# Computing the first gate tile inside the last block steps and running the gate section one column tile ahead

## The chip, the cores and the metric

The kernel runs on one core of one Trainium2 chip. The metric is the device time of one execution in microseconds (us). Before the change it is 1322.64 us, the median of three runs (1315.37 to 1325.59).

The engines are called as in the profile: PE (TensorE) multiplies matrices, PEld is its weight load, DVE (VectorE) and POOL (GpSimd) do element-wise work, ACT (ScalarE) activations and copies, and SP (SyncE) issues the DMAs. Each engine works through its own program in order, and the programs meet at semaphores.

## What is computed

One layer of a hybrid decoder trunk for 512 prompt tokens and 8 x 8 sample tokens, which share all weights. Those 576 tokens are the columns of every activation tile here. In the reference, cut to what this case touches:

```python
xn = rmsnorm(x, ln1_g)
qa, ka, va, pb, gates = jnp.split(xn @ w_in, SPLIT_IN, axis=-1)
y_a = attend(qa, ka, va) @ w_br_a              # prompt: block-sparse attention; sample: over a paged K/V cache
y_b = rwkv7_branch(pb, ...) @ w_br_b
g_a, g_b = jnp.split(jax.nn.sigmoid(gates), 2, axis=-1)
h = x + (g_a * y_a + g_b * y_b) @ w_o
u = rmsnorm(h, ln2_g) @ w_up                   # then conv, SiLU gate, w_down, residual, final norm
```

## The kernel before

The kernel is one program per engine, with the order of the work written out by hand. Its stages, with their place in the profiled execution, are the projections (to about 207 us), a loop of 68 block steps (to about 654 us), the gate section (to about 816 us), the output projection, the up projection with its convolution, and the down projection.

**Products.** Each large product is made of split operands: weights and activations are cut into a high part of type fp32r and a low part, and `split_product` (line 639, its matmuls on L642) adds high x high, high x low and low x high. A product of one 128-wide weight tile with 576 tokens over 8 k-tiles is 48 matmuls of 128x288 (3 parts x 2 token halves x 8). A weight tile comes by DMA into a buffer `wrg`, ACT copies its high part (`w_split`, L1192), which raises `w_hi`, and then POOL subtracts it for the low part (L1459) and raises `w_lo`, always in a fixed order of tiles. PE waits for `w_lo`.

**Block steps.** Step i handles one block of 256 cached keys of a pair of sample sequences; 17 steps make a pair, and the first of a pair takes the new keys instead. PE turns the exponentials of step i (`turn_step`, L1008), multiplies them with the values (`pv_step`, L1027), and makes the next step's logits (`qk_step`, L994). In between DVE takes a minimum (L1851) and sums (L1858), and ACT takes the exponential (L1286) and copies the turned tile (`pt_out`, L1313). The cache blocks come through a ring of three buffers of 2 MB, `kvring`; SP reads the page numbers from a table (L556), waits until the slot is free, and issues four DMAs (L563). Other work is fitted into the steps: the chunks of the RWKV branch and attention units (tables `CHUNK_AT`, `UNIT_AT`), and in steps 61 to 65 the group norm of that branch (`GN_AT`), which ends with `gn_out` on DVE (L2008, L2011) and uses the same PSUM banks as the gate products. ACT and DVE also make the high and low parts of the normalised input there (L1353, L2022).

**End of the pair.** After step 67 DVE finds the selected blocks (`compare`, `select`, L1866 to L1882), ACT exponentiates the weights (`weights`, L1299), DVE normalises (L1888 to L1894) and adds up 17 outputs (`combine`, L1904 to L1912). PE turns the sum (`out_turn`, L1035) and DVE puts it into the attention output `oa` (`o_rows`, L1921), which raises `sa_oo`.

**Gate section.** There are 8 column tiles c. For each, PE makes two gate products (s = 0, 1: 48 matmuls each, waiting for `w_lo` and for `ga_free[s]`), then two branch products (s = 3 from `yb`, s = 2 from `oa`: 24 matmuls each), and counts each in `ga_mm`. DVE scales the gate (`gate_out`, L2062), ACT takes the sigmoid (L1390), DVE multiplies with the branch product (L2082), adds and splits the sum for the output projection (L2086 to L2090, `m_done`). There is one buffer pair per gate weight (`wrg[0]`, `wrg[1]`) and one for the branch weights (`wrg[2]`); SP reloads each when its product is counted (L592, L594). For c = 0 the split of the branch weights, the copies of `yb` and `oa` into high parts (L1362, L1382) and their low parts on DVE (L2067, L2069) lie behind the last step.

Of the kernel before, what the change touches and what calls it, by code (L numbers as in the profile page):

```python
# [16 lines left out]
KT = D // P  # L17
# [241 lines left out]

def unit_of(u):  # L260

    return u // 4, u % 4


def build(nc, xin, kvcache, pages, s0t, sshift, sconv, pvec, consts, lora, w_in, w_br, w_o, w_up, w_down,
          yT, kT_out, v_out, vs_out, wkvp, tsh_out, conv_out, wkvs):
    ctx = ExitStack()
    with ctx:  # L268
# [54 lines left out]
        kvring = [view(a, 4, 2 * WA) for a in (4608, 8704, 17920)]  # L323
# [61 lines left out]
        g0 = view(9216, T)  # L385
        g1 = view(9216 + T, T)
# [133 lines left out]
        def _(e):  # L520
# [30 lines left out]
            e.wait_ge(p_tile, NR + NQ)  # L551

            def fill(f):
# [35 lines left out]
            for c in range(1, NG):  # L589
                for s in range(2):  # L590
                    e.wait_ge(ga_mm, c * 4 + (s - 3))
                    e.dma_start(wrg[s], tile_of(w_in, c + (26 + 8 * s))).then_inc(w_g[s], 16)  # L592
                e.wait_ge(ga_mm, c * 4)
                e.dma_start(wrg[2], tile_of(w_br, c)).then_inc(w_g[2], 16)  # L594

            for i in range(KT):
                if i in (1, 2, 3):
                    e.wait_ge(ga_mm, (0, 4 * NG - 3, 4 * NG - 2, 4 * NG)[i])
# [37 lines left out]
        def _(e):  # L636
# [454 lines left out]
            def end_work(i, part):  # L1091

                if (i, part) in GN_AT:
                    group_norm(GN_AT[i, part])

            qk_step(0)
            for i in range(STEPS):
                turn_step(i)
# [3 lines left out]
                chunk_stage(CHUNK_AT.get((i, 1)))  # L1102
                pv_step(i)
# [9 lines left out]
            def gates(c):  # L1113

                first = c == 0
                for s in range(2):
                    e.wait_ge(w_lo, c * 3 + (W_GATE + s + 1))
                    if first:
                        e.wait_ge(gn_out, s + 3)
                    else:  # L1120
                        e.wait_ge(ga_free[s], c)
                    project(halves_of(s), (wh[s], wlg[s]), (xh, xlg), KT, ga_mm, act_ready=xn_split(1) if first and not s else None)
                if first:
                    out_turn(PAIRS - 1)
                e.wait_ge(w_lo, c * 3 + (W_GATE + 3))
                for s, act in ((3, (ybh, ybl)), (2, (oah, oal))):
                    if first:
# [3 lines left out]
                    else:  # L1131
                        e.wait_ge(ga_free[s], c)
# [45 lines left out]
        def _(e):  # L1178
# [166 lines left out]
            def end_work(i, part):  # L1345
# [8 lines left out]
                if part == 2 and i in (STEPS - 3, STEPS - 2):  # L1354
                    e.wait_ge(gn_mm, 2 * HP + 1)
                    s = i - STEPS + 3
                    w_split(wh[s], wrg[s], w_g[s], 16)
                if part == 2 and i == STEPS - 1:
                    e.wait_ge(sa_pv, STEPS)
                    for hp in range(HP):  # L1360
                        e.wait_ge(gn_out, hp + 1)
                        e.activation(ybh[:, hp, :], yb[:, hp, :], ACT.Copy).then_inc(yb_hi, 1)  # L1362

# [17 lines left out]
            w_split(wh[2], wrg[2], w_g[2], 16)  # L1381
            e.activation(oah[:, :, 0:SEQ], oa[:, :, 0:SEQ], ACT.Copy).then_inc(oa_hi, 1)  # L1382

            def gates(c):

                for s, g in ((0, g0), (1, g1)):
                    if c and s == 0:
                        w_split(wh[2], wrg[2], w_g[2], c * 16 + 16)
                    e.wait_ge(ga_free[s], c + 1)
                    e.activation(g, g, ACT.Sigmoid).then_inc(ga_sig, 1)  # L1390
                    if c + 1 < NG:
                        w_split(wh[s], wrg[s], w_g[s], c * 16 + 32)

            for c in range(NG):
                gates(c)
# [832 lines left out]
```

## Time and profile before

| | us |
|---|---|
| median of three runs | 1322.64 |
| the profiled execution | 1318.78 |
| its span, first to last instruction | 1316.7 |
| PE busy in the span | 1212.2 |
| DVE, POOL, ACT busy | 628.0, 433.4, 409.8 |
| mean granted TensorE clock, as a share of full speed | 0.976 |

The profiled execution is 3.9 us below the median and 2.1 us longer than its span. In the timeline each row has the start in us from the span's start, the duration in us, engine, line, operation and operands, the count, and in brackets the idle time before it and what ended that. A row with a count covers several instructions, the duration then reaches from the first start to the last end. In the table by stretches, the columns are length, busy time and count of each engine, the granted clock of PE, the share of the DMA engines and GB/s.

### The profile page before, as it was taken

To read this page: it belongs to the slowest core of one execution; us is meant where nothing else is said; L and a number is where in the kernel's file an instruction comes from. 1 tells how busy PE (TensorE), PEld (TensorE's weight loads), DVE (VectorE), ACT (ScalarE), POOL (GpSimd) and SP (SyncE) were. 2 spreads that over 40 slices of the span, in tenths; PEclk is the share of its full clock that TensorE was granted. 3 is DMA by queue.
4 is the path that set the end of the run, shared out by engine and by line. 5 is a ranking of instruction groups with operands and counts; after the bars stand their busy time and mean duration, and the time that the engine had idled before them with its cause. 6 is when DMAs were issued, how large, how long until landed. Compare 5 with 4: busy or idle time off the path is not lost. (4 is left out here: it accounts for less than half of the span.)

```text
span 1316.7 us, 33244 instructions
## 1 busy us (share of the span) xinstructions
PE 1212.2 (92%) x14362; PEld 1105.5 (84%) x14362; DVE 628.0 (48%) x1066; ACT 409.8 (31%) x765; POOL 433.4 (33%) x299
## 2 busy tenths in 40 slices
PE   6999997998889888976789999989999999999995
PEld 6988996666766667654589999989999999999994
DVE  6467896444554654555662223234555544470003
ACT  5142331333334332223522222333344333342110
POOL 2333453001110111010123334625555555563440
PEclk9999999999999999998789999999999999999998
DMA  5221215997898789798312222221222222222211
GB/s 210 97 101 72 72 51 232 389 346 292 303 386 329 276 328 380 279 368 304 128 64 82 81 81 97 82 90 65 81 84 92 82 81 81 93 89 89 89 57 72
DMA packets 57252, 216.28 MB, mean 164 GB/s; under 512 B 6610, under 2 KB 6995, under 8 KB 56339
## 3 DMA queue, kind: packets, MB, share of 16 engines
q1 hardware_dynamic: 57106, 214.17, 44.2%
q8 instruction: 113, 1.85, 0.6%
q14 instruction: 33, 0.26, 0.1%
HBM read 207.78 MB, written 6.37 MB: 163 GB/s over the span
## 5 line engine op out<-in xcount | busy, mean ns | idle before, releaser
L642 PE MATMUL ps<-buffer_at 128*128 128x288 f32 (+2 forms) x5760 | 778.3, 298 | 9.9 <-POOL buffer_at L1459 5.0
L642 PEld LDWEIGHTS ps<-buffer_at 128*128 128x128 f32 x5760 | 774.1, 191 | 15.1 <-issue 9.2
L1459 POOL TENSOR_TENSOR buffer_at<-buffer_at 128x1024 fp32r<-128x1024 f32 (+1 forms) x118 | 331.1, 2807 | 359.5 <-ACT buffer_at L1192 358.9
L1192 ACT ACTIVATE buffer_at<-buffer_at 128x1024 fp32r<-128x1024 f32 (+1 forms) x118 | 128.9, 1095 | 288.1 <-PE ps L642 135.0
L1511 POOL TENSOR_TENSOR buffer_at<-buffer_at 128x256 f32<-128x256 f32 x45 | 40.3, 925 | 320.7 <-DVE buffer_at L1751 320.7
L2113 DVE TENSOR_TENSOR buffer_at<-ps,buffer_at 128x512 f32<-128x512 f32 x44 | 30.4, 692 | 126.1 <-PE ps L642 126.1
L1430 ACT ACTIVATE buffer_at<-buffer_at 128x592 f32<-128x592 f32 x44 | 38.8, 882 | 162.4 <-DVE buffer_at L2115 159.2
L1027 PE MATMUL ps<-buffer_at 128*32 128x128 f32 x2048 | 73.5, 282 | 8.4 <-issue 5.2
L1851 DVE TENSOR_REDUCE buffer_at<-ps 128x1 f32<-128x256 f32 (+1 forms) x68 | 28.0, 411 | 109.1 <-PE ps L994 108.9
L994 PE MATMUL ps<-buffer_at 128*32 128x256 f32 x1024 | 69.6, 384 | 5.5 <-DMA buffer_at<-in_kvcache 4.2
L1027 PEld LDWEIGHTS ps<-buffer_at 128*32 128x32 f32 x2048 | 54.4, 112 | 19.3 <-issue 11.5
L2157 DVE TENSOR_TENSOR buffer_at<-buffer_at,ps 128x576 f32<-128x576 f32 x8 | 6.0, 753 | 112.6 <-PE ps L642 112.6
L1286 ACT ACTIVATE buffer_at<-ps,buffer_at 128x256 f32<-128x256 f32 (+1 forms) x68 | 31.6, 465 | 87.3 <-DVE buffer_at L1851 87.3
L994 PEld LDWEIGHTS ps<-buffer_at 128*32 128x32 f32 x1024 | 33.6, 111 | 19.4 <-issue 9.7
L1294 ACT ACTIVATE buffer_at<-ps 128x128 f32<-128x128 f32 x68 | 18.9, 278 | 92.5 <-PE ps L1027 90.7
L1544 POOL COPY buffer_at<-buffer_at 128x18 f32<-128x18 f32 x44 | 23.5, 535 | 73.1 <-DVE buffer_at L2115 73.1
L2125 DVE SCALAR_TENSOR_TENSOR buffer_at<-buffer_at 128x592 f32<-128x592 f32 x44 | 36.7, 835 | 18.7 <-ACT buffer_at L1430 18.7
L835 PEld LDWEIGHTS ps<-buffer_at 64*64 64x64 f32 x1152 | 37.2, 138 | 8.9 <-issue 7.8
L1766 DVE TENSOR_TENSOR buffer_at<-buffer_at,ps 128x512 f32<-128x512 f32 x42 | 28.8, 686 | 31.5 <-PE ps L854 31.5
L835 PE MATMUL ps<-buffer_at 64*64 64x64 f32 x1152 | 41.5, 224 | 1.3 <-issue 1.2
L2062 DVE TENSOR_TENSOR buffer_at<-ps,buffer_at 128x576 f32<-128x576 f32 x16 | 12.1, 758 | 64.0 <-PE ps L642 63.9
L1008 PE MATMUL ps<-buffer_at 128*128 128x128 f32 x128 | 28.2, 302 | 13.6 <-ACT buffer_at L1286 12.3
(230 smaller groups left out, 1293.9 us busy)
## 6 DMA issues: line engine op xcount, KB each, us to landing
buffer_at<-in_kvcache SPq DMA_DIRECT2D x256, 512.0 KB, 6.1
buffer_at<-in_w_up SPq DMA_DIRECT2D x44, 512.0 KB, 3.5
buffer_at<-in_w_in SPq DMA_DIRECT2D x42, 512.0 KB, 3.5
buffer_at<-in_w_down SPq DMA_DIRECT2D x16, 704.0 KB, 4.1
buffer_at<-in_w_br SPq DMA_DIRECT2D x8, 512.0 KB, 3.5
buffer_at<-in_w_o SPq DMA_DIRECT2D x8, 512.0 KB, 3.5
buffer_at<-in_xin SPq DMA_DIRECT2D x4, 576.0 KB, 7.1
buffer_at<-in_xin SPq DMA_DIRECT2D x1, 2304.0 KB, 11.1
```

The lines of the kernel that those rows point to most:

```text
L642: ins = e.matmul(out, lhs, rhs[:, cols], start=(start and i == 0), stop=(stop and i == 2))
L835: i = e.matmul(ps[r, k % 3, j * 256 + hp * C:j * 256 + (hp + 1) * C], lhs[r, hp, :], right, start=True, stop=True)
L994: m_ = e.matmul(ps[32 * hp:32 * hp + 32, 7, 0:BLK], qbd[:, (2 * p + s) * HP + hp, :], kvring[slot_of(f)][:, 2 * s:2 * s + 2, hp * PAGE:(hp ...
L1027: m_ = e.matmul(ps[32 * hp:32 * hp + 32, 6, 0:P], pT[i % 2][:, k, 32 * hp:32 * hp + 32], kvring[slot_of(f)][:, k, WA + hp * P:WA + (hp + 1 ...
L1192: e.activation(hi[:, :, :], raw, ACT.Copy).then_inc(w_hi, 1)
L1286: e.activation(pe_[i % 2][:, 0:w], ps[:, 7, 0:w], ACT.Exp, bias=low[p % 2][:, j:j + 1], scale=-1.0, accum_out=esum[p % 2][:, j:j + 1]).the ...
L1430: e.activation(cc[s], cu[s][:, 2:594], ACT.Identity, bias=pcol("cb", col), scale=pcol("cw2", col)).then_inc(up_c0, 1)
L1459: e.tensor_tensor(lo[:, :, :], raw, hi[:, :, :], ALU.subtract).then_inc(w_lo, 1)
L1511: i = e.tensor_tensor(amt[:, l, :, :], aa[:, 1, :, :], mone("lvl", 128 + 64 * l), ALU.mult)
L1766: e.tensor_tensor(tt[:, :, :, :], tt[:, :, :, :], q8(2), ALU.add).then_inc(ch_te, 1)
L2113: e.tensor_tensor(cu[s][:, 2:514].rearrange("p (h n) -> p h n", h=2), ps[:, 2 * s:2 * s + 2, 0:256], rs[:, 0:512].rearrange("p (h n) -> p ...
L2125: ln.did(e.scalar_tensor_tensor(out=cc[s], in0=cu[s][:, 1:593], scalar=pcol("cw1", col), in1=cc[s], op0=ALU.mult, op1=ALU.add))
```

## The change

The part that moves work (lines of the new kernel's code, unchanged parts left out):

```diff
+GATE_AT = {(STEPS - 3, 0): (0, 0, 1), (STEPS - 3, 2): (0, 1, 4), (STEPS - 2, 0): (0, 4, 5), (STEPS - 2, 2): (0, 5, 8), (STEPS - 1, 0): (1, 0, 1),
+           (STEPS - 1, 2): (1, 1, 8)}
+def gate_products(c, s):
+    if s < 2:
+        return 4 * c - 1 + s if c else 1 + s
+    return 4 * c + (8 - s if c + 1 < NG else 6 - s)
+def gate_tile(c, s):
+    if s < 2:
+        return (s, 3 + s)[c] if c < 2 else 3 * c - 1 + s
+    return min(3 * c + 4, 3 * NG - 1) if c else 2
...
-        kvring = [view(a, 4, 2 * WA) for a in (4608, 8704, 17920)]
+        kvring = [view(a, 4, 2 * WA) for a in (17920, 4608, 8704)]
...
-            e.wait_ge(p_tile, NR + NQ)
...
                 if f >= RING:
                     e.wait_ge(sa_pv, fill_step(f - RING) + 1)
+                elif f == 0:
+                    e.wait_ge(p_tile, NR + NQ)
...
+            for c in range(1, NG + 1):
+                if c < NG:
+                    for s in range(2):
+                        e.wait_ge(ga_mm, gate_products(c - 1, s))
+                        e.dma_start(wrg[s], w_in[c + (26 + 8 * s)]).then_inc(w_g[s], 16)
+                if c > 1:
+                    e.wait_ge(ga_mm, gate_products(c - 2, 2))
+                    e.dma_start(wrg[2], w_br[c - 1]).then_inc(w_g[2], 16)
...
+            def gate_part(c, s, k0, k1):
+                if k0 == 0:
+                    e.wait_ge(w_lo, W_GATE + gate_tile(c, s) + 1)
+                    if c:
+                        e.wait_ge(ga_free[s], c)
+                    else:
+                        e.wait_ge(gn_out, s + 3)
...
             for i in range(STEPS):
-                turn_step(i)
+                if i:
+                    turn_step(i)
...
                 chunk_stage(CHUNK_AT.get((i, 1)))
+                if i == 0:
+                    turn_step(i)
                 pv_step(i)
...
             for c in range(NG):
-                gates(c)
+                if c + 1 < NG:
+                    gate_part(c + 1, 0, 0, KT)
+                    if c == 0:
+                        out_turn(PAIRS - 1)
+                    gate_part(c + 1, 1, 0, KT)
+                branches(c)
```

In words, engine by engine. **PE** makes the product of gate (0, 0) in four pieces in steps 65 and 66: one k-tile (6 matmuls) ahead of the step's `pv_step`, three k-tiles (18) behind its `qk_step`. One k-tile of gate (0, 1) goes ahead of the last `pv_step`, seven behind it. From then on the two gate products of tile c + 1 stand ahead of the branch products of tile c, and the last two pairs of branch products follow one another. `turn_step(0)` stands behind the first two chunk stages.

**ACT** splits the two gate weights in steps 63 and 64 (before: 65 and 66), copies `oa` in step 65 and `yb` in step 66 (before: behind the steps and in step 67), and splits the branch weights in step 67 (before: behind `weights`). Behind `weights` come the sigmoid of gate (0, 0), the split of gate weight (1, 0), the sigmoid of (0, 1), and so on. **DVE** makes the low part of `oa` in step 66 and of `yb` in step 67, scales gate (0, 0) ahead of `compare` and gate (0, 1) after nine of the 17 terms of `combine`. There are two sets of gate tiles. **POOL** takes the weight tiles in the order of their use (`gate_tile`). **SP** reads the page numbers of the first cache block ahead of its wait for the projections, and the ring's slots are at other addresses, so that the last block lies apart from `oah`, `ybh` and the gate tiles.

PE's program in steps 65 and 66 before the change, from the turn of step 65 to the value products of step 66:

```order
L1008 MATMUL ps<-buffer_at 128x128 [waits s_pt,s_exp]
L1008 MATMUL ps<-buffer_at 128x128
L1027 MATMUL ps<-buffer_at 32x128 [waits s_o_out,s_pt]
L1027 MATMUL ps<-buffer_at 32x128 x15
L994 MATMUL ps<-buffer_at 32x256 [waits kv_fill0,s_gate_sum,s_exp]
```

And the same stretch after it (L1028 is the turn, L662 a gate matmul, L1047 the value products, L1014 the logits):

```order
L1028 MATMUL ps<-buffer_at 128x128 [waits s_pt,s_exp]
L1028 MATMUL ps<-buffer_at 128x128
L662 MATMUL ps<-buffer_at 128x288 [waits xn_lo_even,gn_out,w_lo]
L662 MATMUL ps<-buffer_at 128x288 x5
L1047 MATMUL ps<-buffer_at 32x128 [waits s_o_out,s_pt]
L1047 MATMUL ps<-buffer_at 32x128 x15
L1014 MATMUL ps<-buffer_at 32x256 [waits kv_fill2,s_gate_sum,s_exp]
L1014 MATMUL ps<-buffer_at 32x256 x7
L662 MATMUL ps<-buffer_at 128x288 [waits xn_lo_odd]
L662 MATMUL ps<-buffer_at 128x288 x5
```

The first piece stands, with a wait for the group norm, between the turn and the value products of step 65; the next three k-tiles begin behind the logits.

PE's program at the end of the gate section after the change, from the gate products of the last column tile to the first matmul of the output projection:

```order
L662 MATMUL ps<-buffer_at 128x288 [waits gate_free1,w_lo]
L662 MATMUL ps<-buffer_at 128x288 x47
L662 MATMUL ps<-buffer_at 128x288 [waits gate_free3,w_lo]
L662 MATMUL ps<-buffer_at 128x288 x23
L662 MATMUL ps<-buffer_at 128x288 [waits gate_free2]
L662 MATMUL ps<-buffer_at 128x288 x23
L662 MATMUL ps<-buffer_at 128x288 [waits gate_free3,w_lo]
L662 MATMUL ps<-buffer_at 128x288 x23
L662 MATMUL ps<-buffer_at 128x288 [waits gate_free2]
L662 MATMUL ps<-buffer_at 128x288 x23
L662 MATMUL ps<-buffer_at 128x288 [waits m_done,gate_free0,w_lo]
```

The branch products of tile 6 and of tile 7 are neighbours now; before, 96 gate matmuls stood ahead of each pair of branch products.

ACT's program after the change from the last copy of a turned tile on (L1227 is a weight split, L1329 a copy of value products, L1334 the weights' exponential, L1426 a sigmoid):

```order
L1348 ACTIVATE buffer_at<-ps 128x2x8x16 [waits s_pv,s_transposed]
L1227 ACTIVATE buffer_at<-buffer_at 128x1024 [waits w_gate2]
L1329 ACTIVATE buffer_at<-ps 128x128 [waits s_pv,own_acc]
L1334 ACTIVATE buffer_at<-buffer_at 128x17 [waits s_least]
L1426 ACT_TABLE_LOAD
L1426 ACTIVATE buffer_at<-buffer_at 128x576 [waits gate_free0]
L1227 ACTIVATE buffer_at<-buffer_at 128x1024 [waits w_gate0]
L1426 ACTIVATE buffer_at<-buffer_at 128x576 [waits gate_free1]
```

The branch weights moved ahead of `weights`; the split of gate weight (1, 0) still stands behind `weights` and a sigmoid.

## Rows read from the trace of the kernel before

**Rows 1.** The page: busy time of PE, its share, instructions.

```profile
PE 1212.2 (92%) x14362; PEld 1105.5 (84%) x14362; DVE 628.0 (48%) x1066; ACT 409.8 (31%) x765; POOL 433.4 (33%) x299
```

**Rows 2.** Timeline at the last column tile of the gate section.

```profile
797.20 0.33 SPq L594 DMA_DIRECT2D buffer_at<-in_w_br  x1
...
800.64 1.06 ACT L1192 ACTIVATE buffer_at<-buffer_at 128x1024 fp32r<-128x1024 f32 x1 [5.22 <-DMA buffer_at<-in_w_br]
801.78 2.39 POOL L1459 TENSOR_TENSOR buffer_at<-buffer_at 128x1024 fp32r<-128x1024 f32 x1 [3.89 <-ACT buffer_at L1192]
...
816.48 0.76 DVE L2082 TENSOR_TENSOR buffer_at<-buffer_at,ps 128x576 f32<-128x576 f32 x1 [2.44 <-PE ps L642]
```

**Rows 3.** Timeline at the first column tile of the gate section.

```profile
668.32 0.27 PE L1035 MATMUL ps<-buffer_at 128*128 128x128 f32 x1
...
673.48 18.76 PE L642 MATMUL ps<-buffer_at 128*128 128x288 f32 x125 [4.89 <-DVE buffer_at L1921]
...
678.88 0.76 DVE L2082 TENSOR_TENSOR buffer_at<-buffer_at,ps 128x576 f32<-128x576 f32 x1 [3.97 <-PE ps L642]
...
682.08 0.76 DVE L2082 TENSOR_TENSOR buffer_at<-buffer_at,ps 128x576 f32<-128x576 f32 x1 [2.44 <-PE ps L642]
```

**Rows 4.** Busy time by stretches at the first column tile, granted clock behind the engines.

```profile
670.00:675.00 5.00, 1.52 (x6) 1.55 (x7) 4.79 (x9) 0.06 (x1) 0.01 (x1) 0.58 0.23 90
675.00:680.00 5.00, 5.00 (x31) 5.00 (x30) 0.76 (x1) 1.57 (x2) 2.38 (x1) 0.74 0.00 0
```

**Rows 5.** Timeline of steps 64 to 66.

```profile
640.22 1.43 ACT L1353 ACTIVATE buffer_at<-buffer_at 128x576 fp32r<-128x576 f32 x2
...
642.83 0.75 DVE L2008 TENSOR_TENSOR buffer_at<-buffer_at 128x576 f32<-128x576 f32 x1
...
643.61 0.76 DVE L2011 TENSOR_TENSOR buffer_at<-buffer_at,ps 128x576 f32<-128x576 f32 x1
...
644.30 1.08 PE L1027 MATMUL ps<-buffer_at 128*32 128x128 f32 x32 [0.47 <-ACT buffer_at L1313]
...
645.20 1.05 PE L994 MATMUL ps<-buffer_at 128*32 128x256 f32 x16
...
646.77 0.47 ACT L1286 ACTIVATE buffer_at<-ps,buffer_at 128x256 f32<-128x256 f32 x1 [0.98 <-DVE buffer_at L1851]
...
647.39 0.44 PE L1008 MATMUL ps<-buffer_at 128*128 128x128 f32 x2 [1.15 <-ACT buffer_at L1286]
...
648.61 1.08 PE L1027 MATMUL ps<-buffer_at 128*32 128x128 f32 x32 [0.78 <-ACT buffer_at L1313]
```

**Rows 6.** Timeline behind the last step: POOL, DVE and ACT.

```profile
652.67 2.46 POOL L1459 TENSOR_TENSOR buffer_at<-buffer_at 128x1024 fp32r<-128x1024 f32 x1 [1.94 <-ACT buffer_at L1192]
652.93 2.48 DVE L1869 TENSOR_TENSOR buffer_at<-buffer_at 128x256 f32<-128x256 f32 x1
654.39 2.40 ACT L1362 ACTIVATE buffer_at<-buffer_at 128x576 fp32r<-128x576 f32 x4
...
656.79 0.17 DVE L1882 TENSOR_REDUCE buffer_at<-buffer_at 128x1 f32<-128x17 f32 x1
...
660.08 1.28 ACT L1390 ACT_TABLE_LOAD   x1
...
665.82 0.69 ACT L1390 ACTIVATE buffer_at<-buffer_at 128x576 f32<-128x576 f32 x1 [4.46 <-DVE buffer_at L2062]
```

**Rows 7.** Timeline at the start of the block steps.

```profile
195.84 11.23 PE L642 MATMUL ps<-buffer_at 128*128 128x288 f32 x83
...
209.60 10.62 SPq L563 DMA_DIRECT2D buffer_at<-in_kvcache  x12
...
213.40 0.42 PE L1005 MATMUL ps<-buffer_at 128*64 128x128 f32 x1 [3.89 <-ACT buffer_at L1286]
...
237.76 1.07 PE L994 MATMUL ps<-buffer_at 128*32 128x256 f32 x16 [1.79 <-DMA buffer_at<-in_kvcache]
...
242.86 1.07 PE L994 MATMUL ps<-buffer_at 128*32 128x256 f32 x16 [0.25 <-DMA buffer_at<-in_kvcache]
```

More of the change, by code:

```diff
@@ L384, in build @@
         m = view(17920, KT, T)
-        g0 = view(9216, T)
-        g1 = view(9216 + T, T)
+        gt = [[view(a + T * s, T) for s in range(2)] for a in (9216, 11392)]
         hh = view(18176, NF, T)
@@ L587, in _ @@
                     e.dma_start(kT_out, kf[:, :, :]).then_inc(k_stored, 16)
[L589 to L594, printed above, removed]
+            for c in range(1, NG + 1):
[6 more added lines that the diff above has]
+                    e.dma_start(wrg[2], w_br[c - 1]).then_inc(w_g[2], 16)
             for i in range(KT):
                 if i in (1, 2, 3):
-                    e.wait_ge(ga_mm, (0, 4 * NG - 3, 4 * NG - 2, 4 * NG)[i])
+                    e.wait_ge(ga_mm, gate_products(NG - 1, i - 1))
                 elif i >= 4:
@@ L1111, in _, with branches @@
                 chunk_stage(CHUNK_AT.get((i, 3)))
[L1113 to L1119, printed above, removed]
-                    else:
[L1121 to L1127, printed above, removed]
+            def branches(c):
+                e.wait_ge(w_lo, W_GATE + gate_tile(c, 2) + 1)
+                for s, act in ((3, (ybh, ybl)), (2, (oah, oal))):
+                    if c:
+                        e.wait_ge(ga_free[s], c)
+                    else:
                         e.wait_ge((oa_split, yb_split)[s - 2], (2, HP)[s - 2])
@@ L1362, in end_work @@
                         e.activation(ybh[:, hp, :], yb[:, hp, :], ACT.Copy).then_inc(yb_hi, 1)
+                if (i, part) == (STEPS - 1, 0):
+                    w_split(wh[2], wrg[2], w_g[2], 16)
             exp_step(0)
@@ L1380, in _, with gate_sigmoid @@
             weights(PAIRS - 1)
[L1381 to L1390, printed above, removed]
+            def gate_sigmoid(c, s):
+                e.wait_ge(ga_free[s], c + 1)
+                e.activation(gt[c % 2][s], gt[c % 2][s], ACT.Sigmoid).then_inc(ga_sig, 1)
+            for c in range(NG):
+                for s in range(2):
+                    gate_sigmoid(c, s)
                     if c + 1 < NG:
-                        w_split(wh[s], wrg[s], w_g[s], c * 16 + 32)
-            for c in range(NG):
-                gates(c)
+                        w_split(wh[s], wrg[s], w_g[s], 16 * (c + 2))
+                if c:
+                    w_split(wh[2], wrg[2], w_g[2], 16 * (c + 1))
             def h_out(c):
@@ L1516, in _ @@
                 stage(n)
-            for c in range(0, NG):
-                for s in range(3):
-                    w_split(c * 3 + (W_GATE + s), wlg[s], wrg[s], wh[s])
+            for n in range(3 * NG):
+                s = next(s for s in range(3) if n in [gate_tile(c, s) for c in range(NG)])
+                w_split(W_GATE + n, wlg[s], wrg[s], wh[s])
             for i in range(KT):
```

61 lines of the change are left out of this document (39 added, 22 removed).

## The prediction

> **What bounds the kernel now.** I read the page first: PE is busy for 92% of the span [rows 1], so only the places where PE waits or runs slowly can give time back. Then the timeline of the stretch that is changed. In the steady gate section nothing but PE matters. The last product of the first column tile is read at 682.08 us and that of the eighth at 816.48 [rows 2, 3]: seven tiles in 134.4 us, 19.2 each. A tile has 144 matmuls, so one takes 0.133 us, 48 take 6.4, 24 take 3.2, 18 take 2.4 and 6 take 0.8. The first tile is different. The steps are 4.31 us apart (644.30 to 648.61, [rows 5]); one more spacing puts the last value products at 652.92 and their end near 654.0. From there the first tile needs 28.1 us instead of 19.2. Of the 8.9 lost, 4.89 is one wait of PE for DVE's `o_rows` [rows 3], 0.3 the turn before it, and the rest slow clock: behind that wait 24 matmuls last until 678.88, 5.4 us for 3.2, at a granted clock of 0.58 and 0.74 [rows 4], that is a time at the lower of the two levels (1.2 and 2.4 GHz) and then the higher. So I price a restart after such a wait at 2.2 us.
>
> In a step PE is idle 1.15 us ahead of the turn and 0.78 ahead of the value products [rows 5]. That is the room for gate pieces. At the start of the steps PE waits 3.89 us, and then 1.79 and 0.25 for cache blocks [rows 7].
>
> **The change, part by part.** All times are on the axis of the trace before; shifts at the start are added at the end.
>
> *Steps 65 and 66.* The first piece waits for `gn_out` and stands ahead of the value products. `gn_out` of the third head pair rises at 644.37 (643.61 + 0.76), when these products would already run (644.30) [rows 5]. It may also get later. ACT's split of gate weight (0, 1) moves from step 65 to step 64, behind the two copies that end at 641.65 [rows 5]; with 1.06 for the split and 0.08 to POOL's start [rows 2], POOL begins at 642.79. DVE's L2008 begins at 642.83 [rows 5]. Behind the steps a DVE operation of the same kind, with both inputs in SBUF, began 0.26 us after POOL, took 2.48 us, and ended 0.28 after POOL's end at 655.13 [rows 6]. If L2008 is held in the same way, it ends near 645.7, and `gn_out` comes at 646.45, 2.1 later. If DVE is first, nothing is lost. The margin is 0.04 us; I take the held case, since POOL is ahead by the rows, and keep the other as a rival. The page SBUF — State Buffer of the Trainium skill, section Who interferes with whom, says that whichever of the two starts first keeps the shared port pair for the whole instruction and the other blocks fully, whatever their shapes; by that rule the case is all or nothing, 2.1 us or none, and the trace agrees where it shows POOL first (2.48 us).
>
> Then the six matmuls: 0.8 at the higher clock, 1.6 at the lower; I take 1.2. Value products 0.9 (644.30 to 645.20), logits 1.05, 18 matmuls 2.4, turn 0.44, 6 matmuls 0.8, value products 0.9, logits 1.05 [rows 5] lead from 646.5 to 655.25. A step is now 5.6 us long instead of 4.31: 3.2 us of gate work costs 1.3, because PE itself fills the step. The copy of `oa` (at most the 2.4 us of the larger copy of `yb`, [rows 6]) and its subtraction run beside the 18 matmuls and the logits; without that cover they would cost up to 2.4. From the end of the logits to the end of the exponential it is 1.0 (645.20 + 1.05 to 646.77 + 0.47, [rows 5]). I call that point T: 656.25.
>
> *The last step and the chain behind it.* ACT copies `yb` for 2.4 us [rows 6] before it turns to the copied tile (under 0.5, the exponential's duration) and the split of the branch weights, so POOL works on them from T+4.05 to T+6.45. DVE subtracts for `yb` (four of 0.75, as L2008) to T+3.65, scales the gate to T+4.4, and its first comparison meets POOL: it ends at T+6.75. Two comparisons more (0.4 each, my estimate) and the 1.55 from L1869's end to L1882's end [rows 6] give T+9.1. On ACT the weights' exponential (0.3, an estimate below the 0.47 of a wider one), the table load 1.28, the sigmoid 0.69 [rows 6] and the split 1.06 follow, then POOL 2.47 with its start [rows 2]: the low part of gate weight (1, 0) is there at T+14.9. PE, meanwhile, ends its pieces, the last value products (T+3.8) and 42 matmuls (5.6) at T+9.4. So PE waits 5.5 us: the old wait for `o_rows` goes, since `out_turn` now has 6.4 us of matmuls behind it, but the wait for the weights comes in its place. ACT is the reason: the split stands behind `weights`, and that behind DVE's selection. PE restarts at T+14.9 = 671.15.
>
> *The steady section.* Gate (1, 0) takes 6.4 + 2.2 for the clock, `out_turn` 0.4 (0.27 and a handoff, [rows 3]), gate (1, 1) and the branches of tile 0 12.8, then twelve gate products (76.8) and six pairs of branch products (38.4): 137.0, to 808.15. Inside it nothing is late: a weight is ready 7.0 us after its buffer is free (797.20 to 801.78 + 2.39, [rows 2]), and PE has 12.8 us of other products before it asks.
>
> *The end of the section.* This does not hold for the last tile. SP loads the branch weights of tile 7 into the one buffer `wrg[2]` only when the branch products of tile 6 are counted, and PE's next product is that of tile 7. Before, two gate products (12.8 us) covered this load. Now all of it is bare: 7.0 us, to 815.15. After it 48 matmuls with a restart, 8.6: 823.75. Three loads for the output projection are queued right behind that load; I take them as harmless, since in the old order one of them followed directly too. The section ended at 816.48 [rows 2], so this part costs 7.3 us.
>
> *The start.* The projections end at 207.07 (195.84 + 11.23) and the first cache block is requested at 209.60 [rows 7]. In the new order the reads of the page numbers lie ahead of the wait, so up to 2.5 us go. The chunk work ahead of `turn_step(0)` fills part of the 3.89 us of idle time. What the loop can keep is bounded: nothing at one end, the 3.89 at the other, because from the third cached block on PE has waited for the queue in only two places at this stage, 2.04 us together [rows 7]. I take these 2.04 and 0.3 of the idle time: 2.3 us gained. The ring's new addresses and the second set of gate tiles cost nothing; the slots are as large, and the reads that free them the same.
>
> *Sum.* 7.3 - 2.3 = 5.0 us slower. The profiled execution took 1318.78 us, so it would take 1323.8. That execution lies 3.9 below the median; against the median of 1322.64 I predict 1327.6.
>
> **The rivals.** *DVE first.* L2008 gets ahead of POOL, `gn_out` is not late, everything behind comes 2.1 earlier: 1325.5. For it speaks the margin of 0.04 us, against it the order of the rows.
>
> *The clock holds.* The granted clock does not fall in the two waits, or the pieces keep it up. Then both restarts (4.4 us) go: 1323.2, and 1321.1 with DVE first, which is not slower than before. For it: the new waits (5.5 and 7.0) come after long dense stretches. Against it: the old wait of 4.89 also followed more than 12 us of matmuls, and the clock was low behind it [rows 3, 4].
>
> *The pieces hide nothing.* If turns, copies and pieces queue behind one another so that each step grows by its whole 3.2 us, 3.8 us more are lost: 1331.4. Rows 5 speak against it, since two gaps of 1.15 and 0.78 are there in every step.
>
> *Weights late in every tile.* The slower side: in the steady section a weight must be ready 12.8 us after its buffer is free and takes 7.0. If the load or POOL's part grows by more than 5.8 us, PE waits in each tile, for three weights; at 1 us beyond that it is some 18 us over six tiles, 1346. It decides from 5.8 us on. Against it: one load is under way at a time, and the load's 3.4 us (797.20 to 800.64) [rows 2] would have to nearly triple.
>
> **How the numbers follow.** Forecast 0.42, DVE first 0.30, the clock holds (either way) 0.14, pieces hide nothing 0.07, weights late 0.04, something else 0.03. The range goes from 1317, where the clock holds, DVE is first and the start gives its whole 3.89, less the scatter of the runs (1315.37 to 1325.59), to 1336, where the pieces hide nothing and the first piece and both restarts stay at the lower clock longer (about 4 more). A measurement of this kernel tells about 1% (13.2 us) from no change. Beyond it on the slow side lie late weights and part of the unknown rest, 0.07; on the fast side nothing that I can work out reaches 13 us, and I leave 0.05 for the rest.
>
> **What would show it.** In the new profile: PE's wait ahead of gate (1, 0), ended by POOL, of about 5.5 us; one of about 7.0 ahead of the last tile's branch products, also ended by POOL's split; no wait for `o_rows`. The first piece begins near 646.5, less the shift at the start, and L2008 shows one duration near 2.9 if it was held. The first request for a cache block comes some 0.3 us after the last projection, and the wait of 1.79 is gone. The prediction is wrong if the last branch products follow without a gap, if PE does not wait ahead of gate (1, 0), or if PE waits in the steady section.

## The result and the profile after

| | before | after |
|---|---|---|
| median, us (11 runs each) | 1322.31 | 1326.49 |
| lowest to highest, us | 1315.37 to 1327.25 | 1324.34 to 1331.25 |
| span of the profiled execution, us | 1316.7 | 1324.4 |

The change makes the kernel 4.2 us slower by the medians; the ratio of the times is 1.0043, 95% interval 1.0023 to 1.0063, that is 5.7 us, 3 to 8. The forecast was 5.0 us slower. New lines stand 18 to 44 further down: the matmuls of the dense products are L662 now (L642 before), the addition of the group norm L2047 (L2008), POOL's subtraction L1498 (L1459).

First the steps that got gate pieces, in the timeline of PE, DVE and POOL after the change (start, duration, engine, operation, count, idle time before and what ended it).

```profile
642.57 0.42 DVE L1897 TENSOR_REDUCE buffer_at<-ps 128x1 f32<-128x256 f32 x1
642.76 2.35 POOL L1498 TENSOR_TENSOR buffer_at<-buffer_at 128x1024 fp32r<-128x1024 f32 x1 [10.31 <-ACT buffer_at L1227]
642.91 2.82 DVE L2047 TENSOR_TENSOR buffer_at<-buffer_at 128x576 f32<-128x576 f32 x1
...
645.76 0.75 DVE L2050 TENSOR_TENSOR buffer_at<-buffer_at,ps 128x576 f32<-128x576 f32 x1
...
646.61 1.58 PE L662 MATMUL ps<-buffer_at 128*128 128x288 f32 x6 [2.70 <-issue]
...
648.13 1.94 PE L1047 MATMUL ps<-buffer_at 128*32 128x128 f32 x32
...
654.61 1.08 PE L1047 MATMUL ps<-buffer_at 128*32 128x128 f32 x32
...
657.08 0.47 ACT L1321 ACTIVATE buffer_at<-ps,buffer_at 128x256 f32<-128x256 f32 x1 [0.99 <-DVE buffer_at L1890]
...
660.26 1.08 PE L1047 MATMUL ps<-buffer_at 128*32 128x128 f32 x32
```

POOL starts 0.15 us ahead of L2047, which answers to L2008 in [rows 5]: 2.82 us now, 0.75 before. PE stands idle for 2.70 us until `gn_out` lets the first piece go; the profile finds no releaser and writes "issue", but the piece follows the end of L2050 by 0.10 us. The value products behind it take 1.94, those of the next two steps 1.08. These two are 5.65 us apart; the step with the slow products took 6.48 (648.13 to 654.61).

Next the first column tiles, in the same timeline.

```profile
661.24 2.40 POOL L1498 TENSOR_TENSOR buffer_at<-buffer_at 128x1024 fp32r<-128x1024 f32 x1 [16.13 <-ACT buffer_at L1227]
...
661.60 2.32 DVE L1905 TENSOR_TENSOR buffer_at<-buffer_at 128x256 f32<-128x256 f32 x1
...
666.08 0.17 DVE L1921 TENSOR_REDUCE buffer_at<-buffer_at 128x1 f32<-128x17 f32 x1
666.28 0.31 ACT L1334 ACTIVATE buffer_at<-buffer_at 128x17 f32<-128x17 f32 x1 [4.53 <-DVE buffer_at L1921]
666.61 1.28 ACT L1426 ACT_TABLE_LOAD   x1
...
668.50 1.04 ACT L1227 ACTIVATE buffer_at<-buffer_at 128x1024 fp32r<-128x1024 f32 x1
669.61 2.43 POOL L1498 TENSOR_TENSOR buffer_at<-buffer_at 128x1024 fp32r<-128x1024 f32 x1 [5.98 <-ACT buffer_at L1227]
669.75 0.75 DVE L2077 TENSOR_TENSOR buffer_at<-ps,buffer_at 128x576 f32<-128x576 f32 x1
670.41 5.73 DVE L1946 SCALAR_TENSOR_TENSOR buffer_at<-buffer_at 128x128 f32<-128x128 f32 x8
...
672.10 9.08 PE L662 MATMUL ps<-buffer_at 128*128 128x288 f32 x48 [4.96 <-POOL buffer_at L1498]
681.01 0.27 PE L1055 MATMUL ps<-buffer_at 128*128 128x128 f32 x1
```

The old wait of 4.89 us for `o_rows` [rows 3] is gone. Ahead of gate (1, 0) PE now waits 4.96 us for POOL, which waited for ACT's split, which stands behind the exponential L1334, the table load and the sigmoid. At the end of the section:

```profile
812.81 1.06 ACT L1227 ACTIVATE buffer_at<-buffer_at 128x1024 fp32r<-128x1024 f32 x1 [8.42 <-DMA buffer_at<-in_w_br]
813.94 7.01 POOL L1498 TENSOR_TENSOR buffer_at<-buffer_at 128x1024 fp32r<-128x1024 f32 x3 [16.84 <-ACT buffer_at L1227]
...
816.33 17.88 PE L662 MATMUL ps<-buffer_at 128*128 128x288 f32 x117 [7.06 <-POOL buffer_at L1498]
...
825.12 0.76 DVE L2126 TENSOR_TENSOR buffer_at<-buffer_at,ps 128x576 f32<-128x576 f32 x1 [2.42 <-PE ps L662]
```

The load of the last branch weights and its split, covered in [rows 2], now stand bare: PE waits 7.06 us, and the section ends at 825.12 instead of 816.48. The windows show the clock behind each wait (length, busy time and count per engine, granted clock, DMA share, GB/s):

```profile
645.00:650.00 5.00, 3.39 (x42) 3.01 (x46) 2.90 (x4) 0.00 (x0) 0.11 (x1) 0.68 0.00 0
...
670.00:675.00 5.00, 2.90 (x12) 2.91 (x13) 5.00 (x5) 1.63 (x2) 4.49 (x2) 0.57 0.01 3
675.00:680.00 5.00, 5.00 (x31) 5.00 (x30) 1.44 (x6) 0.00 (x0) 0.00 (x0) 0.74 0.00 0
...
815.00:820.00 5.00, 3.67 (x15) 3.67 (x16) 0.00 (x0) 1.32 (x2) 5.00 (x3) 0.50 0.27 111
820.00:825.00 5.00, 5.00 (x37) 5.00 (x36) 0.75 (x1) 0.00 (x0) 0.95 (x1) 0.91 0.00 0
```

0.50 is the lower of the two levels (1.2 of 2.4 GHz); in the windows of 0.68 and 0.57 it stands for most of the busy time. Each of the three follows one of PE's waits, and the clock climbs after it. The waits of PE from 640 to 830 us (releaser, us in total, times, longest):

```profile
PE ps L662 <- POOL buffer_at L1498: 12.0, 2, 7.1
PE ps L662 <- issue: 2.7, 1, 2.7
PE ps L1074 <- DVE buffer_at L2050: 2.0, 1, 2.0
```

In the steady section nothing waits. The start shows the other sign: the first cache block is requested at 207.23 (209.60 before, [rows 7]), and the value products of step 3 begin at 239.43 instead of 241.53; PE's waits for cache blocks there are 0.23 and 0.20 us instead of 1.79 and 0.25.

### The profile page after: what moved, and what is told of

Read it like the earlier page. It is cut to its first block and busy times, and to the rows that moved or that the text cites. A ratio compares the mean times of both kernels' runs of the same rounds, so it can differ in the third digit from the quotient of the medians.

```text
span 1324.4 us, 33243 instructions
## 1 busy us (share of the span) xinstructions
PE 1215.6 (92%) x14362; PEld 1107.4 (84%) x14362; DVE 629.4 (48%) x1066; ACT 409.9 (31%) x765; POOL 433.3 (33%) x299
## 5 line engine op out<-in xcount | busy, mean ns | idle before, releaser
L662 PE MATMUL ps<-buffer_at 128*128 128x288 f32 (+2 forms) x5760 | 780.6, 298 | 19.7 <-POOL buffer_at L1498 17.0
L662 PEld LDWEIGHTS ps<-buffer_at 128*128 128x128 f32 x5760 | 774.9, 191 | 26.1 <-POOL buffer_at L1498 17.9
L1498 POOL TENSOR_TENSOR buffer_at<-buffer_at 128x1024 fp32r<-128x1024 f32 (+1 forms) x118 | 330.8, 2806 | 372.2 <-ACT buffer_at L1227 371.6
L1227 ACT ACTIVATE buffer_at<-buffer_at 128x1024 fp32r<-128x1024 f32 (+1 forms) x118 | 129.0, 1095 | 291.9 <-PE ps L662 139.1
L1047 PE MATMUL ps<-buffer_at 128*32 128x128 f32 x2048 | 74.9, 286 | 5.6 <-issue 3.3
L1014 PE MATMUL ps<-buffer_at 128*32 128x256 f32 x1024 | 70.3, 389 | 4.5 <-DMA buffer_at<-in_kvcache 3.7
L1047 PEld LDWEIGHTS ps<-buffer_at 128*32 128x32 f32 x2048 | 55.8, 114 | 17.0 <-issue 10.5
L1014 PEld LDWEIGHTS ps<-buffer_at 128*32 128x32 f32 x1024 | 33.6, 112 | 19.0 <-issue 9.1
L1329 ACT ACTIVATE buffer_at<-ps 128x128 f32<-128x128 f32 x68 | 18.9, 278 | 97.2 <-PE ps L1047 95.2
L855 PEld LDWEIGHTS ps<-buffer_at 64*64 64x64 f32 x1152 | 37.4, 138 | 13.6 <-issue 9.9
L2077 DVE TENSOR_TENSOR buffer_at<-ps,buffer_at 128x576 f32<-128x576 f32 x16 | 12.1, 757 | 59.1 <-PE ps L662 59.1
L866 PEld LDWEIGHTS ps<-buffer_at 64*64 64x64 f32 x672 | 23.4, 136 | 20.1 <-issue 12.2
```

What stands on the lines that cost most here:

```text
L662: ins = e.matmul(out, lhs, rhs[:, cols], start=(start and i == 0), stop=(stop and i == 2))
L855: i = e.matmul(ps[r, k % 3, j * 256 + hp * C:j * 256 + (hp + 1) * C], lhs[r, hp, :], right, start=True, stop=True)
L1014: m_ = e.matmul(ps[32 * hp:32 * hp + 32, 7, 0:BLK], qbd[:, (2 * p + s) * HP + hp, :], kvring[slot_of(f)][:, 2 * s:2 * s + 2, hp * PAGE:(hp ...
L1047: m_ = e.matmul(ps[32 * hp:32 * hp + 32, 6, 0:P], pT[i % 2][:, k, 32 * hp:32 * hp + 32], kvring[slot_of(f)][:, k, WA + hp * P:WA + (hp + 1 ...
L1227: e.activation(hi[:, :, :], raw, ACT.Copy).then_inc(w_hi, 1)
L1498: e.tensor_tensor(lo[:, :, :], raw, hi[:, :, :], ALU.subtract).then_inc(w_lo, 1)
```

## The experiments

One measure serves most of them. A whole execution scatters by some 10 us, but the stretch from the value products of step 60 to the first read of an output product holds all the gate work and repeats within 0.3 us where nothing in it was touched. It is not free of the clock at its first row: the value products of step 60 take 1.08 us in `lock` and `split2`, 1.68 to 1.94 in the others, which makes those two stretches some 0.7 us shorter ahead of any edit. The stretch is the difference of two row starts, in the profiled execution of each kernel:

| kernel | from, to | stretch, us | median, us | ratio to before, 95% |
|---|---|---|---|---|
| before | 634.93, 822.81 | 187.88 | 1322.31 | |
| after | 635.17, 831.45 | 196.28 | 1326.49 | 1.0043 (1.0023 to 1.0063) |
| `nostart` | 638.00, 834.33 | 196.33 | 1329.70 | 1.0075 (1.0049 to 1.0102) |
| `start` | 640.11, 827.84 | 187.73 | 1317.09 | 0.9966 (0.9944 to 0.9987) |
| `pages` | 633.70, 821.71 | 188.01 | 1318.19 | 0.9987 (0.9961 to 1.0012) |
| `turn0` | 640.93, 828.88 | 187.95 | 1322.43 | 1.0012 (0.9989 to 1.0035) |
| `lock` | 634.15, 828.16 | 194.01 | 1324.48 | 1.0023 (1.0003 to 1.0043) |
| `split` | 636.27, 830.01 | 193.74 | 1323.68 | 1.0019 (0.9995 to 1.0044) |
| `split2` | 639.80, 830.12 | 190.32 | 1322.75 | 1.0013 (0.9988 to 1.0038) |
| `branch` | 637.41, 824.41 | 187.00 | 1318.76 | 0.9989 (0.9969 to 1.0009) |
| `all` | 638.88, 815.86 | 176.98 | 1311.08 | 0.9921 (0.9893 to 0.9950) |

Each ratio is taken against runs of the kernel before on the same chip. Two rows that differ by 2 or 3 us in time have intervals that overlap; what such an edit does is read from the stretch and the timeline.

**`branch`: cover for the last load.**

The first pair of lines is SP's, for the last tile; the second PE's, in `branches`, where b is 0 for the last tile and 2 for the others; the numbers of the last tile are put in for the loop's variable, and the lines in which ACT and POOL split this tile in its new place are left out. The output weights then go round the buffers in the order `O_RAW` and `O_HI`, with their waits, and two of the loads behind them wait for one product more.

```diff
-e.wait_ge(ga_mm, gate_products(NG - 2, 2))
-e.dma_start(wrg[2], w_br[NG - 1]).then_inc(w_g[2], 16)
+e.wait_ge(ga_mm, gate_products(NG - 1, 0))
+e.dma_start(wrg[0], w_br[NG - 1]).then_inc(w_g[0], 16)
...
-project(halves_of(s), (wh[2], wlg[2]), act, HP, ga_mm, k0=HP * (s - 2))
+project(halves_of(s), (wh[b], wlg[b]), act, HP, ga_mm, k0=HP * (s - 2))
...
+O_RAW, O_HI = (3, 1, 2, 0), (2, 1, 0)
...
-e.wait_ge(o_mm, (1, 6, 6, 1)[s])
+e.wait_ge(o_mm, (1, 7, 7, 1)[s])
```

> The changed kernel, but the branch weights of tile 7 go through the buffers of the first gate weight, which are free two products earlier (12.8 us of matmuls for a load that takes 7.0 until POOL is done). Theory (the last tile lost 7.06 us of bare wait and a restart of 2.3 us behind it): both go, about 9.4 us, so 1317.1 where the changed kernel takes 1326.5, ratio to before 0.996; the section ends near 815.7 instead of 825.12, and PE does not wait for POOL ahead of the last branch products. Rival (the wait only moves to the weights of the output projection, whose loads are queued behind): a wait of 5 us or more appears ahead of one of the first three output products, and the time stays above 1322.

The 7.06 us are gone. In the timeline of this kernel PE's row runs through:

```profile
637.41 1.68 PE L1051 MATMUL ps<-buffer_at 128*32 128x128 f32 x32
...
797.76 28.43 PE L666 MATMUL ps<-buffer_at 128*128 128x288 f32 x211
...
824.41 0.76 DVE L2152 TENSOR_TENSOR buffer_at<-buffer_at,ps 128x576 f32<-128x576 f32 x1 [1.14 <-PE ps L666]
```

There are 211 matmuls in 28.43 us, 0.135 each, with no idle time. The stretch is 9.28 us shorter: 7.06 of wait and 2.2 of slow clock behind it. The time fell by 7.7 us between the medians, to 1318.8, and by some 7 by the two ratios (1.0043 and 0.9989). That is less than the theory gave: its ratio of 0.996 lies just below the interval. The rival's 1322 is above it, and no wait came ahead of the output products.

**`lock`: the split that met the addition, one part later.**

```diff
-if part == 2 and i in (STEPS - 5, STEPS - 4):
-    s = i - STEPS + 5
+if (i, part) in ((STEPS - 5, 2), (STEPS - 3, 0)):
+    s = int(part == 0)
```

> The changed kernel, but ACT's split of gate weight (0, 1), and with it POOL's subtraction, comes at the head of step 65 instead of in the middle of step 64, so it no longer meets DVE's addition for the third head pair. Theory (the first piece was late because DVE's addition, 0.75 us, was held by POOL and took 2.82): the addition takes 0.75, the first six gate matmuls begin 2.1 us sooner behind the block product (about 3.1 us instead of 5.2 after the start of that step's exponential chain, near 644.4 on the changed kernel's axis), and all behind it comes 2.1 us earlier: 1324.4. Rival (POOL then meets another DVE operation on the way, the subtraction for oa or yb, and the time is lost there): first piece earlier, but the end of the last step's exponential, 657.55 in the changed kernel, comes less than 0.7 us earlier.

The timeline of this kernel at the same place:

```profile
640.87 0.42 DVE L1897 TENSOR_REDUCE buffer_at<-ps 128x1 f32<-128x256 f32 x1
...
641.20 0.75 DVE L2047 TENSOR_TENSOR buffer_at<-buffer_at 128x576 f32<-128x576 f32 x1
...
642.44 2.36 POOL L1498 TENSOR_TENSOR buffer_at<-buffer_at 128x1024 fp32r<-128x1024 f32 x1 [10.51 <-ACT buffer_at L1227]
642.65 2.77 DVE L2047 TENSOR_TENSOR buffer_at<-buffer_at 128x576 f32<-128x576 f32 x1
642.84 1.02 PE L662 MATMUL ps<-buffer_at 128*128 128x288 f32 x6 [1.84 <-issue]
643.79 1.93 PE L1047 MATMUL ps<-buffer_at 128*32 128x128 f32 x32
...
645.50 1.89 PE L1014 MATMUL ps<-buffer_at 128*32 128x256 f32 x16
```

The first addition is free, and the first piece comes 1.97 us behind the row L1897 instead of 4.04: the 2.1 us of the forecast's held case. POOL now holds the addition for the fourth pair (2.77), for which nothing waits yet. The stretch is 2.27 us shorter, of which 0.7 lies ahead of the edit, at step 60. Counted from the row L1897 the value products of the last step come 1.99 us earlier (15.70 us behind it instead of 17.69), so the rival, with less than 0.7 at that place, falls. Value products and logits behind the piece ran at the lower clock all the same (1.93 and 1.89 us). The time is 2.0 us less, which agrees with the theory but lies within the intervals.

**`split`: the weights of gate (1, 0) first.**

```diff
+w_split(wh[0], wrg[0], w_g[0], 32)
 weights(PAIRS - 1)
...
-if c + 1 < NG:
+if 0 < c + s and c + 1 < NG:
     w_split(wh[s], wrg[s], w_g[s], 16 * (c + 2))
```

> The changed kernel, but ACT splits the gate weight (1, 0) ahead of the exponential of the block weights instead of behind the first sigmoid. Theory (PE's 4.96 us ahead of gate (1, 0) come from ACT's order, and the next thing late is DVE's combination): the wait is gone, gate (1, 0) begins right behind the last 42 matmuls near 667 and takes 6.4, but DVE is held by one more POOL split, its combination ends near 676.5, and PE waits about 3 us ahead of out_turn with slow clock behind it: about 2.5 us faster than the changed kernel, 1324. Rival 1 (the wait is the whole loss): 4.96 + 2.7 of slow clock gained, 1318.9, and no wait ahead of out_turn. Rival 2 (the load of the weight is what is late): ACT stands waiting for the DMA, PE still waits 3 us or more ahead of gate (1, 0), time unchanged.

```profile
662.49 4.95 POOL L1499 TENSOR_TENSOR buffer_at<-buffer_at 128x1024 fp32r<-128x1024 f32 x2 [16.14 <-ACT buffer_at L1227]
662.53 12.24 PE L662 MATMUL ps<-buffer_at 128*128 128x288 f32 x90
...
662.86 2.32 DVE L1906 TENSOR_TENSOR buffer_at<-buffer_at 128x256 f32<-128x256 f32 x1
...
665.10 2.62 DVE L1907 TENSOR_TENSOR buffer_at<-buffer_at 128x256 f32<-128x256 f32 x1
...
673.89 2.18 DVE L1947 SCALAR_TENSOR_TENSOR buffer_at<-buffer_at 128x128 f32<-128x128 f32 x8
...
675.72 2.55 POOL L1499 TENSOR_TENSOR buffer_at<-buffer_at 128x1024 fp32r<-128x1024 f32 x1 [8.27 <-ACT buffer_at L1227]
676.11 2.31 DVE L1952 TENSOR_TENSOR buffer_at<-buffer_at 128x128 f32<-128x128 f32 x1
678.47 0.33 PE L1055 MATMUL ps<-buffer_at 128*128 128x128 f32 x1 [3.70 <-DVE buffer_at L1952]
```

The 42 and 48 matmuls run as one row of 90. But DVE meets POOL three times (2.32, 2.62, 2.31), and PE now waits 3.70 us ahead of `out_turn`, where the theory had 3. The stretch is 2.54 us shorter (2.5 expected). The time is 1323.7 (1324 expected), again within the intervals. Both rivals fall on the rows.

**`split2`: both weights first, the turn inside gate (1, 1).**

```diff
+w_split(wh[0], wrg[0], w_g[0], 32)
 weights(PAIRS - 1)
+w_split(wh[1], wrg[1], w_g[1], 32)
...
-if c + 1 < NG:
+if 0 < c and c + 1 < NG:
...
+gate_part(c + 1, 1, 0, 3 * KT // 4)
 if c == 0:
     out_turn(PAIRS - 1)
-gate_part(c + 1, 1, 0, KT)
+gate_part(c + 1, 1, 3 * KT // 4, KT)
```

> The changed kernel with both gate weights of the second tile split by ACT ahead of the first sigmoids (one ahead of the exponential of the block weights, one behind it), and the last output turn three quarters into gate (1, 1) instead of ahead of it. Theory (behind the first split two things were late together, the combination and the weights of gate (1, 1); with both covered the wait goes for good): PE waits less than 1 us between the last value products and the branch products of the first tile, and the stretch from the value products of step 60 to the first output product is 6.9 us shorter than in the changed kernel, 189.4 instead of 196.3: 1319.6, ratio 0.998. Rival (POOL's two subtractions hold DVE long enough that the output turn is late wherever it stands): a wait of 2 us or more ahead of the turn or behind it, and the stretch no shorter than 193.

```profile
650.55 1.78 PE L662 MATMUL ps<-buffer_at 128*128 128x288 f32 x6 [3.89 <-issue]
...
679.19 5.06 PE L662 MATMUL ps<-buffer_at 128*128 128x288 f32 x36 [0.69 <-POOL buffer_at L1501]
```

Only 0.69 us of wait are left ahead of gate (1, 1), none ahead of the turn. The stretch shrank by 5.96 us of the 6.9. Counted from the matmuls behind the last value products, up to which the program is that of the changed kernel, it is 6.30 (163.88 us instead of 170.18). Ahead of them this execution was 0.3 us slower, although it began step 60 at the higher clock: the rows behind the first piece, which waited 3.89 us instead of 2.70, ran at the lower clock for longer (logits 1.93 instead of 1.25). The rival falls. The time, 1322.75, is 3 us above the expected 1319.6, whose ratio of 0.998 lies just below the interval.

**`all`: the three edits together.** Its edit is the three diffs of `branch`, `lock` and `split2`.

> The changed kernel with the three edits together: branch weights of the last tile through the first gate weight's buffers, the split of gate weight (0, 1) at the head of step 65, both gate weights of the second tile split ahead of the first sigmoids and the turn inside gate (1, 1). Theory (three separate losses that add): 9.3 + 2.3 + 6.9 = 18.5 us off the stretch from the value products of step 60 to the first output product, 177.8 us instead of 196.3, and 1308.0 in time, ratio to before 0.989, which is faster than both kernels. Rival (the losses cover one another, since an earlier section only waits longer for the same loads and for DVE): the stretch stays above 183, the time above 1313.

```profile
648.26 1.03 PE L666 MATMUL ps<-buffer_at 128*128 128x288 f32 x6 [0.63 <-issue]
...
649.22 1.08 PE L1051 MATMUL ps<-buffer_at 128*32 128x128 f32 x32
650.12 1.05 PE L1018 MATMUL ps<-buffer_at 128*32 128x256 f32 x16
...
674.47 5.05 PE L666 MATMUL ps<-buffer_at 128*128 128x288 f32 x36 [0.86 <-POOL buffer_at L1508]
...
815.86 0.75 DVE L2155 TENSOR_TENSOR buffer_at<-buffer_at,ps 128x576 f32<-128x576 f32 x1 [1.15 <-PE ps L666]
```

The stretch is 176.98 us, 19.3 less than in the changed kernel, where 17.5 were the three alone (9.28 + 2.27 + 5.96). Up to the matmuls behind the last value products it is 3.63 us ahead of the changed kernel: 2.06 by the first piece, and 1.57 because the piece, the value products and the logits ran at the higher clock (1.03, 1.08 and 1.05 us instead of 1.58, 1.94 and 1.25). `lock` has the same program up to there and ran two of these rows at the lower clock, so the 1.57 belong to this execution and not surely to the edits. Behind that point it is 15.67 less, and `branch` and `split2` together are 15.5 less there: these two losses add. The kernel takes 1311.1 us, 0.9921 of the kernel before, and beats both. That is 3 us above the 1308.0 expected, whose ratio of 0.989 lies just below the interval.

**The start, in four runs.** `start` is the kernel before with the whole start of the change, `pages` and `turn0` each have one half, and `nostart` is the changed kernel without it:

```diff
-e.wait_ge(p_tile, NR + NQ)
...
+elif f == 0:
+    e.wait_ge(p_tile, NR + NQ)
...
-turn_step(i)
+if i:
+    turn_step(i)
...
+if i == 0:
+    turn_step(i)
 pv_step(i)
```

`pages` has the first two pieces, `turn0` the last two, `start` all of them and the new ring order; `nostart` undoes them in the changed kernel and keeps the ring order, on which the early copies of `oa` rest.

> The kernel before with the part at the start alone: page numbers read ahead of the wait for the projections, ring slots reordered, the turn of step 0 behind the chunk work. Theory (a real lead of about 2.1 us that lasts through the block steps): the logits of steps 3 to 5 begin about 2.1 us earlier than in the kernel before, the wait of 1.79 us for a cache block is gone, and the time is 2 us less, 1320.3, ratio 0.9985. Rival (the lead is swallowed later, by transfers that bound the stage anyway or by waits further on): lead at steps 3 to 5, none left at step 63, and a ratio of 1.000.

> The kernel before with the reads of the page numbers ahead of the wait for the projections, and nothing else of the change. Theory (the gain at the start is the queue's, 2.04 us of waits for the second and third cached block): the first request comes 0.3 us after the last projection instead of 2.5, the value products of step 0 begin no earlier after the projections than before (about 16.5 us behind the product for the last head pair's bonus), those of step 3 about 2 us earlier (31.6 instead of 33.6 us behind the same product), and the time is 2 us less, 1319.3, ratio 0.9985. Rival (the late turn gives most of it): step 3 no earlier than 33, ratio 1.000.

> The kernel before with the turn of step 0 behind the chunk work of its first two parts, and nothing else of the change. Theory (the late turn fills idle time of PE, but step 3 waits for its cache block either way): the value products of step 0 begin about 0.5 us earlier after the bonus product (16.0 instead of 16.5 us), those of step 3 no more than 0.3 us earlier (33.3 or more), the wait for the block is longer instead, and the time is that of the kernel before, ratio 1.000. Rival (it gives most of the gain at the start): step 3 at 32.5 or earlier, ratio 0.998 or less.

> The changed kernel with the part at the start undone: the wait for the projections stands ahead of the reads of the page numbers again, and the turn of step 0 ahead of the chunk work (the order of the ring slots stays). Theory (the gate section alone costs what its traces show, 8.4 us between the value products of step 60 and the first output product, and the start gives about 2.3 back): 1322.3 + 8.4 = 1330.7, ratio to before 1.0064. If the start gives as much as the run of the start alone showed (4.5), and the two parts only add, the changed kernel would be 4.5 below this one: 1331.0, the same within the interval. Rival (the gain at the start is lost later whenever the gate section is the new one): the time is that of the changed kernel, 1326.5.

I count from the product for the last head pair's bonus (207.91 before, 207.89 after) to the value products of step 3: 33.62 us before, 31.54 after, 31.64 in `pages`, 33.44 in `turn0`, 32.04 in `start`. So `pages` and `turn0` show 2.0 us for the queue and 0.2 for the late turn, as expected, but single profiles scatter by as much. In `nostart` step 3 comes only after 35.32 us, 1.7 later than before the change, and the six kernels with the whole change, whose code is the same there, take 31.10 to 33.27 (`lock` and `all` the least, `split` the most). What repeats in all eleven is the first request: 1.68 to 1.69 us behind the bonus product with the old order, 0.66 to 0.67 ahead of it with the new. The means to step 3, 31.9 us in eight kernels with the new order of the reads and 34.1 in three with the old, are 2.2 us apart. The size of the late turn alone stays open. One part of the expectation failed: in `turn0` step 0 did not come 0.5 us sooner but 0.6 later (17.09 us instead of 16.46), where the chunk matmuls ran at low clock (32 in 1.97 us; 1.15 in the changed kernel).

The times of these runs agree with 2 us but don't measure it: 4.5 less with `start` (1.7 to 7.4, so its rival, a ratio of 1.000, falls), 1.7 with `pages` (1.6 more to 5.2 less), and 3.2 between `nostart` and the changed kernel. The rival "lost when the gate section is new" would put `nostart` at 1326.5; it took 1329.7, but its interval overlaps that of the changed kernel, so these two alone don't exclude it. `nostart` lies 8.4 us above the kernel before on its chip (1329.70 against 1321.35), which is what its stretch costs.

Why does no profile show the lead at step 60? From the value products of step 3 to those of step 60, eleven profiled executions took 392.9 to 399.7 us, `pages` the least and `all` the most, with no order by the change. The cause of that scatter was not tried. A lead of 2 us is lost in it in any single execution; in the two of this comparison it had shrunk from 2.10 at step 3 to nothing by step 60 (635.17 and 634.93).

## Why the prediction was right

Point by point, forecast and trace after the change; times in the stretch count from the value products of step 60.

| step of the prediction | forecast | trace |
|---|---|---|
| POOL holds the addition, first piece at | +11.57 | +11.44 |
| first piece to the exponential of step 67 (T) | 9.75 | 10.94 |
| last two steps apart | 5.6 | 5.65 |
| gate (1, 0) begins behind T | 14.9 | 14.55 |
| PE's wait there | 5.5 | 4.96 |
| gate (1, 0) to the end of tile 6 on PE | 137.0 | 137.17 |
| bare load of the last branch weights | 7.0 | 7.06 |
| branch products of tile 7 with restart | 8.6 | 8.79 |
| end of the section against before | +7.3 | +8.4 |
| start | -2.3 | -2.1 at step 3 (-2.2 by the means of the runs) |

"+11.57" is 646.5 less 634.93; 10.94 is 646.61 to 657.55; 137.17 is 672.10 to 809.27 (816.33 less 7.06); 8.79 is 816.33 to 825.12. The section's +8.4 is 825.12 - 635.17 against 816.48 - 634.93.

The one term that was mis-sized is the run of steps 65 and 66 behind the first piece. The prediction gave the piece 1.2 us, halfway between the levels, and then the value products their 0.9 of the higher clock. But the clock is low there, 0.68 in 645:650, behind a wait of 2.70 us that the working itself had found and had priced for little more than its length: the piece takes 1.52 us until the value products, these 1.71 until the logits. That is 1.1 of the 1.2 us missing, and it repeats: from the first piece to the 18 matmuls the prediction has 3.15 us, and the five kernels in which PE waits 2.69 us or more ahead of that piece take 4.40 to 5.28. That the held addition lowers the clock is not shown. In `lock`, where it is free and the wait 1.84 us, the same run takes 4.48; in `all`, with the same program up to there and 0.63 us of wait, it takes 2.83 at the higher clock. What else decides it stays open.

One reading of the working was incomplete, without harm to its sum: of the 3.7 us of slow clock in the old first tile only 2.2 stand behind the wait for `o_rows`; the others lie ahead of it, in the 96 gate matmuls from 654.04 on, which took 14.3 us, with a granted clock of 0.78 from 655 to 660.

The two bare waits were foreseen in place, releaser and size. That they cost their length and a restart of 2.2 us each is shown for the last one by `branch` (9.28 for 7.06). For the first, `split` shows that the wait for the weights stands in front of the late combination, so that moving the one alone returns 2.5 of some 7.5 us, and `split2` returns 6.0.

Of the rivals, "DVE first" fell on the row of 2.82 us, and `lock` shows what it would have been worth, 2.0 to 2.1 us at the rows behind the addition. The prediction called this order on a margin of 0.04 us, with 0.42 against 0.30; POOL was 0.15 ahead, here and in `split2`. The call was a narrow one, and luck has a part in it. "The clock holds" fell in the windows, 0.57 and 0.50. "The pieces hide nothing" fell: steps 66 and 67 are 5.65 us apart with 3.2 us of gate work in them, 4.31 without. "Weights late in every tile" fell: PE waits for POOL in two places only.

By the medians the change costs 4.2 us, and the forecast of 5.0 has a section that was 1.1 us too cheap. With 2.1 for the start the sum would be 6.3, near the 5.7 of the ratio; that the medians come within 1 us of the forecast is in part luck. What the start really gives in time, 2 or 4 us, these runs leave open.

## What to carry to other kernels

When an order is shifted by a tile, look at both ends of it: the steady part here lost nothing, but the last tile had no later products left to cover a load into a single buffer, and the first one moved the wait from one late engine to the next. A wait of PE can cost a restart besides its length, here 2.2 us behind one of 7.06, and an edit that removes one is worth the distance to whatever is late next. For effects of 2 us in a kernel that scatters by 10, compare a stretch between two rows that the edits don't touch, not the whole time, and look at the clock at its first row.

## What the runs showed of the hardware

Two subtractions of POOL back to back hold DVE twice, once per subtraction (2.32 and 2.62 us in `split`; in the changed kernel the second of the two, with POOL idle, took 0.41). The scaled additions of the combination, eight in a row, took 2.18 us in `split`, where POOL began only 0.35 us before their end, and 5.73 in the changed kernel, where two subtractions of POOL (2.43 and 2.45) fell into them. The scaling L2077, which reads one operand from PSUM, began 0.14 us behind POOL at 669.75 and took its 0.75 us all the same. That an operation with two inputs in SBUF waits and this one, with one of them in PSUM, doesn't agrees with the Trainium skill, SBUF — State Buffer, section Who interferes with whom.

The conversion of a gated tile to its high part (L2132, one input) was held as well. The changed kernel's timeline at two tiles:

```profile
810.96 0.46 DVE L2132 CAST buffer_at<-buffer_at 128x576 fp32r<-128x576 f32 x1
...
826.19 2.73 POOL L1498 TENSOR_TENSOR buffer_at<-buffer_at 128x1024 fp32r<-128x1024 f32 x1 [5.24 <-ACT buffer_at L1227]
826.70 2.53 DVE L2132 CAST buffer_at<-buffer_at 128x576 fp32r<-128x576 f32 x1
```

It takes 0.46 us alone and 2.53 beside POOL. The same section of the skill lists casts among the operations that can take the shared pair; this trace agrees.
